# Layer 0's first two token tiles projected from x before it is divided by its rms, with all projection weights loaded in place

### What is the reference?

```python
def rms_norm(x, g):
    y = xf * lax.rsqrt(jnp.mean(xf * xf, axis=-1, keepdims=True) + EPS)
    return (y * g.astype(jnp.float32)).astype(x.dtype)
...
h = rms_norm(x, gains[0])
z = h @ w_in      # columns q | k | v | indexer q, k, head weights | conv | gates
q = rope(q); k_new = rope(k); qi = rope(qi); ki_new = rope(ki)
```

### What was edited?

In layer 0 the special tile's 48 columns (now loaded ahead, with the two columns behind them, and first) and tile 0's 128 columns are multiplied by the gain alone and split (HS, HT). Their products with the weights run before the inverse rms is known; it is formed for these tokens apart, one value per partition (TR), and multiplied in where ScalarE copies the result from PSUM to SB. Tile 0 goes to banks 3 to 5, and the two tiles' steps alternate. The raw weights are all loaded at the start, two tiles a transfer, to the place of the low half of WQ, and the low half is then computed in place. The thirds are taken in the order of the columns; the sums of squares of the second and third of them move from VectorE to GpSimd. The projection of tile 1 (n=2) runs whole before the loop of turns, mixed with the sums and broadcasts of the second and last third.

```diff
+EARLY = slice(NEW0, NTOK)
...
+            for p in range(HALF):
+                if p == 1:
+                    sp.dma_start(X[:, :, edge_side(0, 0)], d["xT"][:, :, edge_side(0, 0)]).then_inc(x_in[0], 16)
+                sp.dma_start(WQR[:, 2 * p:2 * p + 2, 1, :],
+                             d["w_qkv"][2 * p:2 * p + 2].rearrange("a p c -> p a c")).then_inc(wq_in[p], 16)
...
# GpSimd
             for k in range(KT):
                 wq_lo(0, k)
+            for i in range(1, NCH):
+                for j in range(KT):
+                    edge_add(0, i, j)
...
# TensorE
                 if l == 0:
-                    edge_sums(0, 0, 0)
-                    edge_broadcast(0, 0, 0)
-                    proj(0, range(0, 4))
+                    token_sums(0, SQS, MS)
+                    for k in range(KT):
+                        proj(0, range(k, k + 1))
+                        if k == 1:
+                            token_sums(1, SQT, P)
+                        if k >= 2:
+                            proj(1, range(k - 2, k - 1))
+                        if k == 4:
+                            edge_sums(0, 0, 0)
+                        if k == 6:
+                            edge_broadcast(0, 0, 0)
+                    proj(1, range(KT - 2, KT))
+                    proj(2, range(0, 2))
                     edge_sums(0, 0, 1)
-                    proj(0, range(4, 6))
+                    proj(2, range(2, 4))
                     edge_broadcast(0, 0, 1)
-                    proj(0, range(6, 8))
+                    proj(2, range(4, 6))
+                    edge_sums(0, 0, 2)
+                    proj(2, range(6, 8))
+                    edge_broadcast(0, 0, 2)
...
# ScalarE
-            edge_squares(0, 0, range(KT))
+            token_squares(0)
+            token_high(0)
             wq_high(0, range(1))
+            token_squares(1)
+            token_high(1)
+            token_root(0)
+            wq_high(0, range(1, 2))
+            edge_squares(0, 0, range(3))
+            wq_high(0, range(2, 3))
+            edge_squares(0, 0, range(3, KT))
+            wq_high(0, range(3, 4))
+            token_root(1)
+            wq_high(0, range(4, 5))
             edge_root(0, 0, 0)
...
+            wq_high(0, range(5, KT))
+            h_rows(0, 0, range(KT))
             edge_squares(0, 1, range(KT))
...
+                    if l == 0 and n < 2:
+                        act.wait_ge(token_dve, DVE_MADE["rs%d3" % n])
+                        for b in range(3):
+                            act.wait_ge(proj_done, n * 3 + b + 1)
+                            nc.scalar.activation(SB[0:m, b * QG:(b + 1) * QG], PS[0:m, 3 * n + b, 0:QG], ACT.Copy,
+                                                 scale=TR[0:m, 2, n:n + 1]).then_inc(sb_copied, 1)
+                        return
...
                 if l == 0:
+                    past_split(0)
                     copy_out(0)
                     put_v(0)
-                    h_rows(0, 1, range(6, KT))
-                    past_split(0)
-                    edge_squares(0, 2, range(KT))
+                    edge_squares(0, 2, range(4))
+                    edge_root(0, 0, 1)
+                    stage(0)
+                    edge_squares(0, 2, range(4, KT))
...
+                    copy_out(1)
+                    h_rows(0, 1, range(KT))
+                    edge_root(0, 0, 2)
+                    h_rows(0, 2, range(KT))
+                    act.wait_ge(hq_lo, NCH * KT)
...
# VectorE
+            token_rows(0)
+            token_low(0)
+            token_rows(1)
+            token_low(1)
+            for j in range(KT):
+                edge_add(0, 0, j)
+                if j == 3:
+                    token_newton(0)
+            token_newton(1)
+            edge_newton(0, 0, 0)
+            hn_rows(0, 0, range(KT))
             past_low(0)
...
                 rotate(0)
+                if l == 0:
+                    edge_newton(0, 0, 1)
+                    lo_parts(0)
+                    hn_rows(0, 1, range(KT))
+                    edge_newton(0, 0, 2)
+                    hn_rows(0, 2, range(KT))
```

More of the change, by code:

```diff
@@ L29 @@
 GROUP = NH // NKV
+ACT_MADE = {n: i + 1 for i, n in enumerate(("square0", "high0", "square1", "high1", "mean0", "std0", "mean1", "std1"))}
+DVE_MADE = {n: i + 1 for i, n in enumerate(("raw0", "low0", "raw1", "low1") + tuple("rs%d%d" % (c, i) for c in (0, 1) for i in range(4)))}
+NTSUM = 2
 KT = D_MODEL // P
@@ L196, in side, with edge_side @@
     return slice(SIDES[i] * CWL[l], (SIDES[i] + 1) * CWL[l])
+def edge_side(l, i):
+    return side(i) if l else slice(i * CW, (i + 1) * CW)
+EARLY = slice(NEW0, NTOK)
 assert all(p[1] + PIECE >= p[2] for p in PARTS)
@@ L353, in build @@
         assert 2880 + 3 * PIECE * 4 <= 10 * (256 - NKV * HD) * 4
-        RAW = own("RAW", [P, 2, QC], F32)
+        r_raw = region(2 * QC * 4)
+        RAW = at("RAW", [P, 2, QC], F32, r_raw)
+        HT = at("HT", [P, 2, KT, P], F32R, r_raw)
+        HTF = at("HTF", [P, KT, P], F32, r_raw + KT * P * 4)
+        assert 2 * KT * P * 4 <= 2 * QC * 4
+        TR = own("TR", [P, 3, 2], F32)
         DR = [RAW[:, 0, 0:UCOLS], RAW[:, 1, 0:UCOLS], at("DR2", [P, UCOLS], F32, r_w + 4 * UCOLS * 4)[:, :],
@@ L403, in build @@
         raw_in = [sem("raw_in0"), sem("raw_in1")]
-        rx_in = [sem("rx_in%d" % i) for i in range(3)]
+        wq_in = raw_in + [sem("wq_in2"), sem("wq_in3")]
+        token_act, token_dve = sem("token_act"), sem("token_dve")
         hi_split = sem("hi_split")
@@ L528, in raw_q @@
         def raw_q(l, k):
-            return RX[:, k - 2, :] if l == 0 and 2 <= k < 5 else RAW[:, k % 2, :]
+            return RAW[:, k % 2, :] if l else WQR[:, k, 1, :]
         block = ctx.enter_context(nc.Block())
@@ L538, in _ @@
         def _(sp):
-            sp.dma_start(X[:, 4:KT, side(0)], d["xT"][:, 4:KT, side(0)]).then_inc(x_in[0], 16)
             sp.dma_start(CST[:, :], d["consts"]).then_inc(inputs_in, 16)
-            sp.wait_ge(x_in[0], 32)
-            for l in range(DEPTH):
[L543 to L553, removed]
+            for p in range(HALF):
[3 more added lines that the diff above has]
+                             d["w_qkv"][2 * p:2 * p + 2].rearrange("a p c -> p a c")).then_inc(wq_in[p], 16)
+            sp.dma_start(X[:, :, edge_side(0, 1)], d["xT"][:, :, edge_side(0, 1)]).then_inc(x_in[1], 16)
+            sp.dma_start(V[:, 9, :], d["past_v"][0]).then_inc(past_in, 16)
+            sp.dma_start(PR[:, :, :], d["past_k"][0]).then_inc(past_in, 16)
+            sp.wait_ge(x_in[2], 16)
+            sp.dma_start(X[:, :, 2 * CW:EARLY.start], d["xT"][:, :, 2 * CW:EARLY.start]).then_inc(x_in[2], 16)
+            sp.wait_ge(proj_done, 6)
+            for l in range(DEPTH):
+                for k in range(KT if l else 0):
+                    sp.wait_ge(raw_split, l * NRAW + k + 1)
                     sp.dma_start(RAW[:, k % 2, :], d["w_qkv"][bass.ds(l * KT + k, 1), :, :]
@@ L875, in proj, with rows_of @@
                     passes = ((0, 0), (0, 1), (1, 0))
+                    early_ = l == 0 and n < 2
+                    b0 = 3 if early_ and n else 0
+                    def rows_of(a, k):
+                        if early_:
+                            return (HS, HT)[n][:, a, k, 0:m]
+                        return H[:, a, k, t * P:t * P + m]
                     def product(k, a, w, b):
-                        return nc.tensor.matmul(PS[0:m, b, 0:QG], H[:, a, k, t * P:t * P + m],
+                        return nc.tensor.matmul(PS[0:m, b0 + b, 0:QG], rows_of(a, k),
                                                 WQ[:, k, w, b * QG:(b + 1) * QG],
@@ L882, in proj @@
                     for k in ks:
-                        if n == 0:
+                        if early_:
+                            pe.wait_ge(token_act, ACT_MADE["high%d" % n])
+                            pe.wait_ge(token_dve, DVE_MADE["low%d" % n])
+                        elif n == 0:
                             pe.wait_ge(hq_hi, l * NCH * KT + k + 1)
                             pe.wait_ge(hq_lo, l * NCH * KT + k + 1)
+                        if n == 0:
                             pe.wait_ge(raw_split, l * NRAW + k + 3)
-                        if k == 0 and n in (1, 3):
+                        if k == 0 and l == 0 and n in (2, 3, 6):
+                            thirds = {2: 1, 3: 2, 6: 3}[n]
+                            pe.wait_ge(hq_hi, thirds * KT)
+                            pe.wait_ge(hq_lo, thirds * KT)
+                        if k == 0 and l and n in (1, 3):
                             pe.wait_ge(hq_hi, (l * NCH + (n + 3) // 2) * KT)
@@ L891, in proj @@
                             for b in range(3):
-                                if k == 0 and n:
-                                    pe.wait_ge(sb_copied, (l * 9 + n - 1) * 3 + b + 1)
+                                if k == 0 and n and not early_:
```

(114 more changed lines are left out.)

49 lines of the change are left out of this document (30 added, 19 removed).

### What did one profiled run look like?

The page is one execution under the profiler, slowest core; times in us unless marked ns, Lnnn a source line. Parts: engine busy times, 40 slices in busy tenths (PEclk is TensorE's granted clock), DMA queues, the critical chain, the costliest instruction groups (busy, mean ns, idle before and its releaser), DMA issues.

```text
span 3160.6 us, 54501 instructions
## 1 busy us (share of the span) xinstructions
PE 3038.3 (96%) x20484; PEld 2905.1 (92%) x20484; DVE 2176.6 (69%) x3824; ACT 1077.5 (34%) x1994; POOL 1253.9 (40%) x736
## 2 busy tenths in 40 slices
PE   5999999999999999999989999999999999999998
PEld 4989998669989999999979999986799899999998
DVE  6259998955585656775472699989556856576735
ACT  5430112861343333333244301138414433343321
POOL 2023333004536764445330233320154477644460
PEclk8999999999999999999999999989999999999999
DMA  3121224113323446754331212230133344467533
GB/s 138 55 74 41 68 89 135 41 46 112 117 84 119 150 135 222 245 193 172 103 122 61 67 42 74 95 129 28 69 115 100 102 129 149 140 242 263 172 129 110
DMA packets 164576, 369.51 MB, mean 117 GB/s; under 512 B 18529, under 2 KB 60097, under 8 KB 164417
## 3 DMA queue, kind: packets, MB, share of 16 engines
q10 hardware_dynamic: 114144, 209.45, 18.6%
q1 hardware_dynamic: 50272, 157.96, 15.8%
HBM read 261.53 MB, written 105.83 MB: 116 GB/s over the span
## 4 chain that ended last, share of the span: by engine, by line
PE 80%; DVE 11%; DMA 3%; issue 2%; ACT 2%; POOL 1%; ACTq 1%; SPq 0%; DVEq 0%; POOLq 0%
PE PS L795 25%; PE PS L1205 16%; PE PS L1270 13%; PE PS L804 8%; PE PS L878 5%; PE PS L1057 2%; PE PS L1098 2%; PE PS L1080 2%; PE PS L966 1%; PE PS L928 1%; PE PS L910 1%; DVE X L2207 1%; DVE X L2213 1%; DVE HN L2162 1%; DMA HN<-f_keep 1%
## 5 line engine op out<-in xcount | busy, mean ns | idle before, releaser
L795 PE MATMUL PS<-H,W 128*128 128x358 f32 (+1 forms) x4032 | 663.5, 327 | 0.0
L795 PEld LDWEIGHTS PS<-H,W 128*128 128x128 f32 x4032 | 662.1, 189 | 0.1
L616 POOL TENSOR_TENSOR W<-RAW,ones 128x1024 fp32r<-128x1024 f32 x80 | 157.5, 1969 | 843.0 <-PE PS L795 791.1
L1270 PE MATMUL PS<-FB,DW 128*128 128x268 f32 (+1 forms) x3456 | 424.5, 285 | 1.3 <-DVE FB L2788 1.3
L1270 PEld LDWEIGHTS PS<-FB,DW 128*128 128x128 f32 x3456 | 423.9, 188 | 1.7 <-POOL DW L751 1.7
L2431 DVE TENSOR_SCALAR_CACHE_REDUCE PASS<-SC,TC,CST 128x400 bf16<-128x400 f32 x372 | 356.1, 1021 | 1.7
L1205 PE MATMUL PS<-TT,WF 128*128 128x268 f32 (+1 forms) x2688 | 339.1, 285 | 0.0
L1205 PEld LDWEIGHTS PS<-TT,WF 128*128 128x128 f32 x2688 | 333.9, 188 | 0.1
L1205 PE MATMUL PS<-H,WF 128*128 128x268 f32 (+1 forms) x2016 | 259.4, 286 | 3.9 <-POOL WF L711 2.2
L1205 PEld LDWEIGHTS PS<-H,WF 128*128 128x128 f32 x2016 | 252.8, 189 | 5.1 <-issue 5.1
L878 PE MATMUL PS<-WQ,H 128*128 128x364 f32 (+1 forms) x1296 | 241.2, 342 | 11.8 <-POOL WQ L623 5.2
(11 more groups left out here) (261 smaller groups left out, 4943.1 us busy)
## 6 DMA issues: line engine op xcount, KB each, us to landing
RAW<-in_w_slab SPq DMA_DIRECT2D x168, 512.0 KB, 3.6
RAW<-in_w_half SPq DMA_DIRECT2D x56, 384.0 KB, 4.3
DR<-in_w_half SPq DMA_DIRECT2D x56, 384.0 KB, 3.7
FL<-f_keep ACTq DMA_DIRECT2D x18, 1072.0 KB, 11.6
FL<-f_keep ACTq DMA_DIRECT2D x18, 1056.0 KB, 10.2
f_keep<-TB ACTq DMA_DIRECT2D x48, 268.0 KB, 4.3
f_keep<-TB ACTq DMA_DIRECT2D x48, 264.0 KB, 4.4
SK<-in_w_half SPq DMA_DIRECT2D x32, 384.0 KB, 3.6
```

The source lines that it names most:

```text
L616: g_.tensor_tensor(hi, raw, one, ALU.mult).then_inc(hi_split, 1)
L795: mm = nc.tensor.matmul(PS[:, b0 + c, 0:cw], W[:, s, w, k, :], act[:, a, k, c * cw:(c + 1) * cw], start=(first and w == 0 and a == 0), sto ...
L1270: last = nc.tensor.matmul(PS[:, to + c, 0:qw], DW[s][:, w, kk - u * UNITK, :], down_act(q, a, kk, c * qw, (c + 1) * qw), start=(kk == 0 an ...
```

### How fast was the old version?

| | before |
|---|---|
| median of 3 runs | 3160.0 us (3157.47 to 3160.6) |
| profiled execution: time, span | 3160.6 us, 3160.6 us |
| TensorE busy | 3038.3 us, 96% |
| VectorE, ScalarE, GpSimd busy | 2176.6, 1077.5, 1253.9 us |

### What did the forecast say?

It took the start of tile 2's projection as decisive, TensorE being nearly full from there: last third at 97 us plus some 8 us, near 104 instead of 95.9, sum +8 us. Predicted 3167 us, 8 in 10 between 3155 and 3176.

### Did it help?

New time over old: 1.0072, so slower.

The kernel after took 3183.9 us (median of 4, 3180.3 to 3185.9) against 3160.3 us for the kernel before (median of 4): a ratio of 1.0072, 95% interval 1.006 to 1.0084, so 0.7% slower. Run again on another occasion it took 3183.5 us against 3157.8 us, a ratio of 1.0083 (1.007 to 1.0097). The prediction had the sign, but its range ended at 3176 us.

A forecast was written before the change was run, and what follows sets the result against it.

The forecast's parts named there:

- the sign: Whole kernel: slower by over 0.2% given chance 0.52, within 0.2% 0.31, faster by over 0.2% 0.17.
- booked as added: Layer 0: second and third thirds come one behind the other after the first; last rows to 97 us, against 77.6 before.
- The rival, a loss of TensorE's own: Tile 1's projection out of the turns leaves them bare, clock low; putting it back gives 12 us or more; no chance stated.
- +8 us: Layer 0's early stage: tile 2's projection starts near 104 us instead of 95.9, TensorE idling between 82 and 104 us.
- The base: Kernel before: the fourth projection (tile 2) taken to start at 95.9 us, from where TensorE is nearly full.
- The base for tile 1, 79 us: Kernel before: the third projection (tile 1) taken to start at 79 us.
- forecast ready at 97 us: Last third of layer 0: root and broadcast at 89 us, rows to 97, against 77.6 before.
- some 8 us of turning, storing and staging: Tile 0, after the last third: ScalarE turns to it only then, so tile 2's projection starts near 104 us.
- first sums at 38 us: First third's sums, behind the projection steps of the fifth weight tile, put at 38 us; ScalarE waits for them.
- first third 58: First third's rows, taking 7.6 us after a broadcast at 50 us, put at 58 us.
- The third projection: Tile 1's projection, 72 products, put at 58 to 70 us, against a start of 79 us before.
- what the change removes: Start of layer 0: first projection no longer waits for a squared, summed and broadcast third, about 13 us of start.

### Why was the prediction right in sign and too small?

The change let the first products start at 13.9 us instead of 25.3 us and had the special tile's and tile 0's projections done at 56.7 us instead of 72.9 us, and the kernel still became 0.7% slower (3183.9 against 3160.3 us, ratio 1.0072, interval 1.006 to 1.0084). The main cause is that the three normalised thirds, on which the stage behind depends, came 24 us later: the last one was ready at 101.7 us instead of 77.6 us, and what had to wait for it, the turning of tile 1, started 22.3 us later (127.7 against 105.4 us). What follows took the same time, 3055 us. The lateness was complete when the first of the thirds was ready (58.3 against 33.0 us); from the first to the last third the kernel after took 43.4 us and the kernel before 44.6 us.

*Where the chain became late.* The first third had its squares added up at 27.5 us (15.6 us before), behind the preparation of the two early tiles: 11.9 of the 25.3 us. Its sums over the partitions and its broadcast, 1.5 us of TensorE's time, then stood in TensorE's order behind projection steps that themselves waited for split weights, so its first row came at 50.7 us instead of 23.2 us: 15.6 us more. (Its rows, once begun, took 2.2 us less.) ScalarE rounds the sixth weight tile only behind the root that these sums feed, so the late sums held the splits up in turn. With these two small groups of matmuls moved up by two steps each, and nothing else changed, the kernel took 3172.4 us where the unchanged one took 3183.5 us on the same chip: 11.1 of the 25.7 us lost there. So the place of these two groups is shown to be a cause. The other 11.9 us are read from the traces alone: the first square of the first third was taken at 17.1 us instead of 10.2 us, and the copy and the seven additions on VectorE, with GpSimd's splits beside them, ran over 9.9 us instead of 4.8 us. No run took that away.

*The second and last third.* The prediction booked as added that the second and third thirds now both come behind the first, one behind the other and joined by sums on GpSimd, with the last ready at 97 us. They follow each other in the kernel before too, and as slowly (44.6 us from the first third to the last, 43.4 us after), so this stretch adds nothing to the lateness. It can still be shortened, and the time follows: with seven of eight squares left out of these two sums it took 31.3 us, the last third was ready 12.1 us sooner, and the kernel, at 3168.2 us, lay 12 to 15 us below the kernel after by the ratios. GpSimd in place of VectorE costs 2.8 us of this stretch by the trace; by the times, ratio 1.0067 with the sums back on VectorE against 1.0072 and 1.0083, that share is not resolved.

*The rival, a loss of TensorE's own* (tile 1's projection taken out from among the turns, which stay bare and at a low clock), is ruled out as the main cause. With tile 1's projection put back among the turns the kernel took 3181.6 us, ratio 1.0074, against the 12 us or more that this theory asked for, although the next projection then ran at the full clock. The low clock fell on the first 18 products of tile 1 instead (5.50 us), so this does not show what it costs alone.

*The step that failed is the size of the sum, "+8 us", from 95.9 to 104 us; it should have been 22.3 us.* Four of its terms were off, all to the same side:
- The base was misread. At 95.89 us the kernel before starts the second quarter of the projection of tile 2; the first quarter starts at 91.99 us. That is 3.9 us. (The base for tile 1, 79 us, was misread in the same way: it is 73.65 us. The sum does not use it.)
- The last third was forecast ready at 97 us and was ready at 101.7 us, 4.7 us. The forecast had followed the second third to 87 us rightly (87.7 us) but gave the last one's root and broadcast 2 us. Its sums waited until the second third's rows were written (TensorE stood for 6.6 us), and the broadcast waited for 3.6 us behind 18 products. With the sums, root and broadcast taken ahead the last third was ready 4.0 us sooner.
- From the last third to tile 2's projection the forecast put some 8 us of turning, storing and staging and added 7 (97 to 104 us), and 10.2 us were measured (101.7 to 111.9 us), 3.2 us more: the turnings ran at half clock (8 of them in 1.90 us instead of 1.07 us) and the chain of copies, stores and splits of the two tiles was underrated.
- The first 18 products of that projection took 5.58 us instead of 3.22 us, 2.4 us that the sum did not have at all, since it left out what the idle time would do to the clock.

8.1 + 3.9 + 4.7 + 3.2 + 2.4 = 22.3 us. The path was right, late thirds that hold back the turnings and tile 2's projection, and most early times were too: first sums at 38 us (37.6 measured), last weight remainder 47 (47.4), first broadcast 50 (49.9), first third 58 (58.3). The third projection was not: put at 58 to 70 us, it started at 65.7 us, behind a copy out of its banks, and its products, spread between the sums and broadcasts, ended only at 93.4 us. Nor was it said where the lateness is made: the prediction had the first third at 58 us, did not set it against the 33 us of before, and so listed the early stage under what the change removes. Its range ended 8 us above its sum of +8 us; the four terms missed 14 us.

One statement of the Trainium skill bears on this. The page "SBUF — State Buffer", section "SBUF: two separate sides", says that an operation of VectorE with two inputs in SBUF and one of GpSimd that reads SBUF exclude each other for the whole instruction. The trace agrees: with the first third's sums moved up, two steps of the root on 120x3 elements took 2.16 and 2.45 us beside GpSimd's splits, and 0.16 us each where GpSimd stood idle. The root took 7.7 us there instead of 1.3 us, of which TensorE's broadcast waited for 1.34 us.

What stays open: with the first third's sums moved up, 15.4 us of the last third's lateness (93.0 against 77.6 us) and 14.6 us of the time (3172.4 against 3157.8 us) are left. By the traces, 12.2 us of it are the later end of the first third's additions, which no run changed. The early placing of the last third's root and the sums on VectorE shortened the stretch from the first to the last third by 4.5 and 2.8 us when each was tried alone; whether they add up was not tried, and how much the loading of the weights in place gains or costs by itself was not either.

### What carries over to other kernels?

A product that is started early is worth only what it pulls in behind it. When work is moved to the front, find the next thing that the following stage needs complete (here the last normalised third), and follow its whole chain through every engine's program order, link by link against the kernel before, to see which link becomes late; a matmul group of 1 us that feeds that chain should stand ahead of long groups that wait for other data. And read the base of a difference as carefully as the forecast: find the first instruction of the group, not one of its later parts.

### What did the runs show of the hardware that was not expected?

TensorE's granted clock fell where the kernel starved it, and the work that ended the wait paid for it. From 100 to 110 us the kernel after was granted 0.50 of the full speed (1.2 of 2.4 GHz) after about 20 us in which TensorE was busy for less than half the time; the 18 products at 111.9 us took 5.58 us, and the next 18, at 118.1 us, 3.23 us. Before the change both groups took 3.2 us. The Trainium skill, page "TensorE: Matmul & The Clock Gate", Part 1, says that "the default state is throttled, and activity releases the throttle"; the trace agrees as far as the clock fell in the starved stretch and was back at 1.00 from 118 us, after TensorE had been busy from 112 us on. For the first 30 us it does not decide: the profile gives 1.00 there for the kernel after, although nine products took 2.94 us, against 1.66 us from 33 us on.

A copy out of PSUM with a scale per partition took 0.54 to 0.57 us in the kernel after (six of them, of 48x364 and 128x364 elements), where the plain copies of these sizes took 0.45 to 0.48 us in the kernel before: about 0.09 us more.
